# Doubled pieces of the feed-forward and query projections: the lower products of one piece interleaved with the upper products of the next

## The edit

A new function `doubled_run` takes a whole run of n pieces (22 in a feed-forward layer, 8 and 4 in the two query projections) in the place of n calls of `doubled_by_feature`. Piece 0's upper products stand alone, in 256-wide form as before. Then, for each further piece i, the 16 512-wide upper products of piece i alternate one by one with the 16 256-wide lower products of piece i-1, and the last piece's lower products stand alone at the end. So piece i-1 is signalled done, and its lower buffer and banks are handed on, together with the end of the upper products of piece i. In the feed-forward layers the short products that spread the row factors (`f + "R"`) follow step 1 in the place of piece 0. The number, shapes and operands of the products are unchanged.

```diff
+            def doubled_run(k, l, name, n, fresh, src=hT2, both=hT2_both, between=None):
+                parts_ = [part(k.plan, l, name, i) for i in range(n)]
+                banks = [[k.bank(name, 2 * i + e) for e in range(2)] for i in range(n)]
+                steps = [(e, c) for e in range(2) for c in range(KC)]
+
+                def upper_step(i, e, c):
+                    up, _ = halves_of(parts_[i], KC)
+                    return mm(banks[i][e].rearrange("p (n t) -> p n t", n=2), up[:, c, e * P:(e + 1) * P], both[c],
+                              start=(c == 0), stop=False, skip_group_check=True)
+
+                def lower_step(i, e, c):
+                    _, lo = halves_of(parts_[i], KC)
+                    return mm(banks[i][e][:, T:2 * T], lo[:, c, e * P:(e + 1) * P], src[0][:, c, :],
+                              start=False, stop=(c == KC - 1), skip_group_check=True)
+
+                for i in range(n):
+                    for e in range(2):
+                        pe.wait_ge(*k.free(name, 2 * i + e))
+                    pe.wait_ge(*parts_[i].upper())
+                    if i == 0:
...
+                        m.then_inc(upper_used, 1)
+                        continue
+                    pe.wait_ge(*parts_[i - 1].lower())
+                    pe.sem_inc(S("held"), 1)
+                    for e, c in steps:
+                        u = upper_step(i, e, c)
+                        m = lower_step(i - 1, e, c)
+                    u.then_inc(upper_used, 1)
+                    m.then_inc(parts_done, 1)
+                    if i == 1 and between:
+                        between()
+                pe.wait_ge(*parts_[n - 1].lower())
+                for e, c in steps:
+                    m = lower_step(n - 1, e, c)
+                m.then_inc(parts_done, 1)
...
-                for i in range(8):
-                    doubled_by_feature(k, 0, "wq", i, (k, "h2T", "upper1", l * 12 + 8), src=hT1, both=hT1_both)
+                doubled_run(k, 0, "wq", 8, (k, "h2T", "upper1", l * 12 + 8), src=hT1, both=hT1_both)
...
+                    doubled_run(k, l, f + "gu", FC, (k, f + "T", "upper_gain", (l * 4 + n) * 4), between=spread_rstd)
...
-                for i in range(4):
-                    doubled_by_feature(k, l, "xq", i, (k, "xT", "upper_gain", (l * 4 + 2) * 4))
+                doubled_run(k, l, "xq", 4, (k, "xT", "upper_gain", (l * 4 + 2) * 4))
```

More of the change, by code:

```diff
@@ L967, in doubled_by_feature @@
                 m.then_inc(parts_done, 1)
+            def doubled_run(k, l, name, n, fresh, src=hT2, both=hT2_both, between=None):
[15 more added lines that the diff above has]
+                    if i == 0:
+                        up, _ = halves_of(parts_[0], KC)
+                        for m_ in range(2):
+                            for c in range(KC):
+                                if c % 2 == 0:
+                                    wait_for_half(fresh, m_, c)
+                                for e in range(2):
+                                    m = mm(banks[0][e][:, (1 - m_) * T:(2 - m_) * T], up[:, c, e * P:(e + 1) * P],
+                                           src[m_][:, c, :], start=(m_ == 0 and c == 0), stop=False,
+                                           skip_group_check=True)
+                        m.then_inc(upper_used, 1)
[13 more added lines that the diff above has]
+                m.then_inc(parts_done, 1)
@@ L1405, in ffn, with spread_rstd @@
                     transposes(k, f + "T", x, "x_new", (l * 4 + n) * TT, busy=2)
[L1406 to L1415, removed]
+                    def spread_rstd():
+                        pe.wait_ge(S("diag"), (l * 4 + n) * TT + TT)
+                        pe.sem_inc(S("held"), 1)
+                        pe.wait_ge(*k.free(f + "R"))
+                        for t in range(TT):
+                            m = mm(k.bank(f + "R")[:, t * P:(t + 1) * P], ones, diag[:, t, :], start=True, stop=True,
+                                   skip_group_check=True)
+                        m.then_inc(k.fill_sem(f + "R"), 1)
+                    doubled_run(k, l, f + "gu", FC, (k, f + "T", "upper_gain", (l * 4 + n) * 4), between=spread_rstd)
                     for nb in range(2):
```

## What the kernel has to compute

```python
def swiglu(x, w_gate, w_up, w_down):          # D_FF = 2816, called 4 times
    return (jax.nn.silu(x @ w_gate) * (x @ w_up)) @ w_down

def memory_xattn(h, m, wq, wk, wv, wo):       # called 2 times
    q = (h @ wq).reshape(B, T, MEM_HEADS, MEM_HEAD_DIM)
    ...

def peer_ffn(h, wq, k1, k2, u, v):            # called 2 times
    ...
        q = (xc @ wq).reshape(PEER_CHUNK, PEER_HEADS, 2, PEER_HALF).astype(f32)
    ...
```

## The kernel as it stood

| | us |
|---|---|
| median of 3 runs | 3289.28 (3288.59 to 3289.49) |
| span of the profiled execution | 3284.7 |
| busy: TensorE matmul / weight load | 3248.1 (99%) / 2881.0 (88%) |
| busy: VectorE / ScalarE | 2439.6 (74%) / 1579.0 (48%) |
| mean granted TensorE clock | 0.998 |

### Its profile

One profiled execution on the slowest core, in us unless ns is written; L12 is line 12 of the kernel. 1 busy time (PEld: TensorE's weight loads), 2 busy tenths in 40 slices (PEclk: granted clock), 3 DMA queues, 4 the chain that ended last, 5 costly groups with the idle time before them and its releaser, 6 DMA issues.

```text
span 3284.7 us, 51201 instructions
## 1 busy us (share of the span) xinstructions
PE 3248.1 (99%) x20584; PEld 2881.0 (88%) x20584; DVE 2439.6 (74%) x3562; ACT 1579.0 (48%) x1899; POOL 107.8 (3%) x33
## 2 busy tenths in 40 slices
PE   8999999999999999999999999999999999999999
PEld 6889999888889899998888878888888888888887
DVE  7879996777887769986667777666667576666675
ACT  4544553333334544554443335455554454555553
POOL 0014000000000032000000000000000000000000
PEclk9999999999999999999999999999999999999999
DMA  9455577778884345676666775544445555534453
GB/s 398 173 184 180 206 255 275 272 276 287 280 290 176 103 169 191 215 262 225 210 215 232 247 251 217 194 179 143 165 169 184 188 199 196 176 142 166 169 191 143
DMA packets 172323, 689.09 MB, mean 210 GB/s; under 512 B 12427, under 2 KB 79011, under 8 KB 99381
## 3 DMA queue, kind: packets, MB, share of 16 engines
q1 hardware_dynamic: 167924, 664.97, 57.1%
q10 hardware_dynamic: 4162, 20.83, 1.7%
HBM read 650.08 MB, written 35.68 MB: 209 GB/s over the span
## 4 chain that ended last, share of the span: by engine, by line
PE 65%; DVE 2%; ACT 1%; issue 1%; DVEq 0%; ACTq 0%
PE ps L959 12%; PE ps L1378 10%; PE ps L907 7%; PE ps L1034 7%; PE ps L965 7%; PE ps L913 4%; PE ps L1041 3%; PE ps L929 3%; PE ps L935 1%; PE ps L1339 1%; PE ps L997 1%; PE ps L1066 1%; PE ps L954 1%; DVE weights_lower L2188 1%; PE ps L1004 1%
## 5 line engine op out<-in xcount | busy, mean ns | idle before, releaser
L1657 ACT ACTIVATE weights_upper<-weights 128x2048 fp32r<-128x2048 f32 x520 | 996.4, 1917 | 1458.4 <-issue 517.7
L2188 DVE TENSOR_TENSOR weights_lower<-weights,weights_upper 128x2048 fp32r<-128x2048 f32 x498 | 1139.2, 2288 | 468.5 <-ACT weights_upper L1657 467.9
L907 PE MATMUL ps<-hT_span,weights_upper 128*128 128x256 f32 x4352 | 548.2, 284 | 0.0
L907 PEld LDWEIGHTS ps<-hT_span,weights_upper 128*128 128x128 f32 x4352 | 531.6, 192 | 5.8 <-issue 4.4
L959 PE MATMUL ps<-hT_span,weights_upper 128*128 128x512 f32 x1664 | 397.3, 391 | 0.0
L959 PEld LDWEIGHTS ps<-hT_span,weights_upper 128*128 128x128 f32 x1664 | 305.7, 188 | 59.3
L913 PE MATMUL ps<-hT_span,weights_lower 128*128 128x256 f32 x2240 | 291.6, 283 | 0.7 <-DVE weights_lower L2188 0.7
L913 PEld LDWEIGHTS ps<-hT_span,weights_lower 128*128 128x128 f32 x2240 | 278.8, 192 | 0.9 <-DVE weights_lower L2188 0.9
L1378 PE MATMUL ps<-weights_upper,hidden_lower 128*128 128x512 f32 x1008 | 250.8, 391 | 0.0
L1378 PE MATMUL ps<-weights_upper,hidden_upper 128*128 128x512 f32 x1008 | 248.9, 389 | 0.0
L1378 PE MATMUL ps<-weights_lower,hidden_upper 128*128 128x512 f32 x1008 | 248.9, 389 | 0.0
(11 more groups left out here) (442 smaller groups left out, 4126.2 us busy)
## 6 DMA issues: line engine op xcount, KB each, us to landing
weights<-in_parts SPq DMA_DIRECT2D x264, 1024.0 KB, 4.8
weights<-in_experts SPq DMA_DIRECT2D x256, 1024.0 KB, 4.9
scr<-gates SPq DMA_DIRECT2D x32, 1024.0 KB, 8.3
work<-in_ada_s SPq DMA_DIRECT2D x96, 256.0 KB, 5.3
gates<-h SPq DMA_DIRECT2D x16, 1024.0 KB, 4.8
gates<-work SPq DMA_DIRECT2D x16, 1024.0 KB, 4.8
weights<-in_ada_w SPq DMA_DIRECT2D x6, 2048.0 KB, 12.3
scr<-in_ada_l SPq DMA_DIRECT2D x35, 256.0 KB, 6.0
```

The costliest lines, as they stand in the source:

```text
L907: m = mm(bank[:, e * T:(e + 1) * T], up[:, c, e * P:(e + 1) * P], src[1 - n][:, c, :], start=(e == 0 and n == 0 and c == 0), stop=False, s ...
L1657: f(upper[:, p_.r % SPLIT, :], raw[:, p_.r, :], ACT.Copy).then_inc(upper_ready, 1)
L2188: v.tensor_tensor(lower[:, s, :], raw[:, p_.r, :], upper[:, s, :].bitcast(F32), ALU.subtract)\
```

## Expected

TensorE was taken to bound the touched stretches. The 1,664 reordered pairs were to stay at 347 ns each and hand-offs to cost nothing, so the changes summed to zero: 3289 us, range 3277 to 3297 us.

## On the chip

About level: a run takes 0.28% more time than it did.

| | before | after |
|---|---|---|
| median, us | 3288.53 (8 runs) | 3297.35 (8 runs, 3295.92 to 3298.99) |
| ratio, 95% interval | | 1.0028 [1.0019, 1.0037] |
| span of the profiled execution, us | 3284.7 | 3295.5 |
| mean granted TensorE clock | 0.998 | 0.998 |

What follows compares the result with a forecast made beforehand.

Steps and rivals of the forecast that it cites:

- TensorE sets the time of the touched stretches: Upper and lower products there have no idle time before them; only a different cost of a pair moves the end.
- a fixed cost: In every product, about 11 ns are not columns, whatever the order; a 512-wide plus 256-wide pair stays at 347 ns.
- The hand-offs: VectorE's lower half starts later but is wanted a step later; 5.23 us of work fits the 5.56 us step, no cost.
- The slower rival: Later hand-off makes TensorE wait about 0.3 us in every second feed-forward step, some 13 us, 3302 us; slower chance 0.14.
- The faster rival: Weight loads hide better in alternation: one remainder gone saves 18 us, 3271 us; both 37 us, 3253 us; faster chance 0.18.

## Looking back

### Why the prediction was wrong

The forecast was no change, 3289 us, within 3277 to 3297 us; the kernel took 3297.35 us, 0.28% more than before and just above the range. To slower by over 0.2% the prediction had given a chance of 0.14. The main cause is the alternation of widths itself: a 512-wide product behind a narrower one takes longer than behind its equal. In the changed kernel every wide product stands behind a narrow one, and a pair takes 353.5 ns where a pair in blocks took 347.9 ns; 1,664 x 5.6 ns are 9.3 us, and the touched stretches grew by 8.7 us. With the same step but its products in two blocks, 16 wide and then 16 narrow, the kernel took 3288.32 us, as before the change; with all products 512 wide, still alternating, the pair was 453 ns, twice 226.7 ns, with nothing added.

Point by point:

- *TensorE sets the time of the touched stretches, and only another cost of a pair can move the end.* Right. There was no idle time before the products in either trace.
- *What a product costs beside its columns is a fixed cost, and stays when the order changes; a pair stays at 347 ns.* This step failed. The argument for it was circular: with two widths alone, the proportion always leaves the same remainder at both. A third width bears it out for steady blocks: 256, 384 and 512 columns take 120.0, 173.3 and 226.7 ns, so each 128 columns add 53.3 ns and 13.3 ns remain. But the price also depends on the product before. The first five 512-wide products behind a block of 256-wide ones took 233.3, 235.9, 228.3, 232.4 and 230.9 ns, and the first 256-wide one behind a wide block 113.4 ns. A change to the wide product and back costs 20 ns net in blocks of 16, 16.6 ns in groups of four and 6.8 ns one by one, but it comes 1, 4 and 16 times in a step: the step takes 5.57, 5.61 (kernel 3292.42 us) and 5.65 us.
- *How the step went wrong.* 228 and 119 ns were averages over blocks of 16 and already held the disturbed products at their start: 16 wide products in a block take 27 ns more than 16 x 226.7 ns. The merged line of a timeline cannot show that; the starts of its single products can, and they were in the trace of before. Worked out from them, groups of four came to 3293 us ahead of the run (3292.42 us). These starts would have shown that the order matters, but not what this change costs: the first spacings behind a change of width, 233.3 + 113.4 ns, add up to the steady 346.7 ns, no loss at all.
- *The hand-offs, which now free buffers and banks later, cost nothing.* Right. VectorE still had 5.22 us of work in a step and ended 0.42 us before it was released again, and with the late hand-off kept and the products back in two blocks the kernel took 3288.32 us beside 3288.25 us.
- *The slower rival, waits of TensorE for VectorE's lower halves, 3302 us.* It did not happen; TensorE waited nowhere in the steps. The time came out on that side for another reason.
- *The faster rival, weight loads that hide better.* It did not come about: the narrow products fell from 119.5 to 116.8 ns on average, but the wide ones rose from 228.4 to 236.8 ns. Whether weight loads had a part in either is not shown.

The Trainium skill (TensorE: Matmul & The Clock Gate, Back-to-back issue gap) gives the isolated gap of a product at full clock as N / 2.4 + 2.5 ns, by estimate 109 and 216 ns here, and a measured 131 ns at N=512 for a stream of weight loads and products. The trace has 120.0 and 226.7 ns for these float32r products, and shows that the neighbour's width matters, of which that section says nothing; the measurement decides.

What stays open is why the wide product is slower behind a narrower one. No weight load is seen to stick out in streams of one width, since 128 columns add the same 53.3 ns from 256 to 384 as from 384 to 512. But the load of 128 columns is on record with 187 to 192 ns, longer than a 256- or a 384-wide product takes by itself, and no run varied the loads, so a part of theirs where widths change is not ruled out. The records show starts and not what holds a product back inside TensorE.

### What to carry to other kernels

Keep products of one width together: in the float32r streams of this kernel, in blocks of 16, each return from 256 to 512 wide cost 27 ns over the next five products, and the change back gave only 7 ns of it back. One change and return cost less in shorter groups (20, 16.6 and 6.8 ns in groups of 16, 4 and 1), but there were more of them, and the sum per step rose (20, 66 and 109 ns). So the price of one change, read at one group length, does not carry over to another. Before costing a reordering from block averages, cut the blocks: read the distance between starts at the edge and in the middle of a block apart, because a reordering turns middles into edges. Where groups of products alternate, busy times of the two groups overlap and cannot be compared with those of blocks.

### What was not expected of the hardware

- Alternating 512- and 256-wide products settle into a pattern of three pairs (236 + 113, 233 + 117, 241 + 120 ns), and not into a sum of two constants; 512 with 384 settles into 237.7 + 175.8 ns against 226.7 + 173.3 ns.
- Alternating banks, weight buffers and accumulation groups product by product cost nothing with 512-wide products: 453 ns for a pair.
